# Gathering tokens for a mixture of experts: products with a selection matrix, or row transfers from device memory

## The chip, the cores and the metric

The kernel runs on one core of a Trainium2 chip. The metric is device time of one execution in microseconds (us). All data is float32.

## The reference

The program is a decoder trunk of two layers over 256 tokens of 1024 features. In each layer a mixer is followed by a LayerNorm, and then by a hierarchical mixture of experts and a second LayerNorm. Cut to what matters here:

```python
x = LN(alpha * x + mixer(x))                 # first LayerNorm of the layer
lg = x @ w_rg + b_rg                         # 4 group scores per token
le = x @ w_re + b_re                         # 32 expert scores
g  = argmax(lg);  two best experts inside g  # TOP_K = 2, with weights w
y[token] += w * ((silu(x @ w_gate[e]) * (x @ w_up[e])) @ w_down[e])
x = LN(alpha * x + y)                        # second LayerNorm of the layer
```

There are 32 experts with three weight matrices of 2 MB each in each layer, and 512 pairs of token and expert.

## The kernel before

Each engine has one program written out by hand, and semaphores order them. Weights stream through `ring`, nine slots of 2 MB. SP issues these loads. In a layer the ring holds experts 0 to 2 before the stage starts; after that the loads for expert e + 3 are issued one by one, gate and up when the products of expert e that read them are done (`gu_done`), down after `down_done`. Lines 305 to 308 are this loop.

Pairs are sorted by expert into 512 slots. Tile t is tokens 128t to 128t + 127. VectorE works out each pair's slot (L1488 to L1498), and then compares the slots with 0..511 (L1502, L1505). The result `pick[:, t, slot]` is 1 where a token of tile t goes to that slot. TensorE multiplies x by `pick`, which gives `xsT`: the tokens in slot order, features on the partitions. `x_every(t, c)` takes every eighth feature, beginning with c, as the stationary operand, because the expert weights come as `(p k) c -> p k c`: partition p holds rows 8p to 8p + 7. Slots 0 to 127 are gathered first (L723), and slots 128 to 511 in eight products of 384 columns, `gather(0)` to `gather(7)` (L730). `gather(0)` and `gather(1)` come before expert 0's gate and up products, and the others stand between its steps. ScalarE and VectorE take turns to copy the results out of PSUM.

An expert handles 64 slots from its first one on, the window `xw`, which GpSimd copies out of `xsT` (L404). `expert_in` makes the gate and up products (L741, L742) into `bank[4]`. ScalarE copies them to `gu` (L1064, L1072). `expert_turn` transposes them (L747), ScalarE applies the silu (L1068) and VectorE the product with up (L1522). `expert_down` makes the down products (L752, L753), ScalarE copies them to `yw` (L1076), and `expert_out` adds them to the tokens' rows in `bank[0..3]` with a selection matrix `sel` (L761) that VectorE makes (L1545, L1548). `rows` is made once per layer by L812 and two ScalarE copies (L1087): it holds each token's slots and weights as rows, and `select` needs it. `alpha_x(t)` (L818) starts the accumulation of a tile with alpha times x. The order on TensorE after expert 0's down products is `gather(6)`, `gather(7)`, slot rows, `alpha_x(0)`, `expert_in(1)`, `expert_turn(1)`, `alpha_x(1)`, `expert_down(1)`, `expert_in(2)`, `expert_out(0)`, `expert_turn(2)`, `expert_out(1)`, and then a loop over experts 3 to 29. A part for experts with more than 64 tokens stands behind an `If` near the end of each layer.

`keep_clock(n)` (L435) issues n products of the identity that nobody reads. One float32 product is two instructions in the trace; a transpose is one.

The first LayerNorm of a layer (`layernorm(0)` and `layernorm(2)`) subtracts and scales in place on `x_tok` (L1155) and then writes `x_tok` by halves of 512 features (L1162). The router's transposes (L442) wait for each half.

Of the kernel before, what the change touches and what calls it, by code (L numbers as in the profile page):

```python
# [46 lines left out]
C_ID, C_UP, C_ONE, C_CAUS, C_IOTA, C_EPS, C_ROW, C_ALPHA = 0, 128, 256, 384, 512, 1024, 1025, 1026  # L47
N_CONST = 1154
# [8 lines left out]
def program(nc, a, out):  # L57
# [3 lines left out]
    with ctx:  # L61
# [20 lines left out]
        mxi = sb("mxi", [1, 1], i32)  # L82
        small = sb("small", [128, 176])
# [6 lines left out]
        def w_(lo, n, parts=128, p0=0):  # L90
            return work[p0:p0 + parts, lo:lo + n]
# [10 lines left out]
        row = cst[:, C_ROW:C_ROW + 1]  # L102

# [25 lines left out]
        rt = w_(11776, 768)  # L129

# [38 lines left out]
            "gather_ps gather_act gather_dve rows_ps rows_evac offs_ready xw_ready gu_done gu_evac turn_done "  # L169
# [24 lines left out]
        GATHER = [0, 1, 7, 2, 3, 0, 1, 7]  # L194
# [17 lines left out]
        def x_every(t, c):  # L212

            return x_tok[:, t, :].rearrange("q (p k) -> q k p", k=KT)[:, c, :]
# [125 lines left out]
        def _(pool):  # L340
# [12 lines left out]
            for L in range(2):  # L353
# [42 lines left out]
                pool.wait_ge(S["gather_ps"], 10 * (L + 1))  # L396
                pool.wait_ge(S["gather_act"], 5 * (L + 1))
                pool.wait_ge(S["gather_dve"], 5 * (L + 1))
# [26 lines left out]
        def _(pe):  # L425
# [272 lines left out]
            def moe(L):  # L698
# [21 lines left out]
                pe.wait_ge(S["pick_ready"], 2 * L + 1)  # L720
                for c in range(KT):
                    for t in range(NT):
                        last = mm(bank[2 + c // 4][:, 128 * (c % 4):128 * (c % 4) + 128], x_every(t, c),  # L723
                                  pick[:, t, 0:128], start=(t == 0), stop=(t == NT - 1))
                    if c % 4 == 3:
                        last.then_inc(S["gather_ps"], 1)

                def gather(c):
                    for t in range(NT):
                        last = mm(bank[GATHER[c]][:, 0:384], x_every(t, c), pick[:, t, 128:512],  # L730
                                  start=(t == 0), stop=(t == NT - 1))
                    last.then_inc(S["gather_ps"], 1)
                pe.wait_ge(S["pick_ready"], 2 * L + 2)
                gather(0)
                gather(1)


# [54 lines left out]
                pe.wait_ge(S["gather_act"], 5 * L + 1)  # L792
                pe.wait_ge(S["gather_dve"], 5 * L + 1)
# [5 lines left out]
                pe.wait_ge(S["gather_act"], 5 * L + 2)  # L799
                gather(5)  # L800
                expert_down(0, 0, 0)
                pe.wait_ge(S["gather_dve"], 5 * L + 2)
                gather(6)
                pe.wait_ge(S["gather_act"], 5 * L + 3)
                gather(7)

                pe.wait_ge(S["gather_dve"], 5 * L + 3)
                pe.wait_ge(S["gather_act"], 5 * L + 4)
# [10 lines left out]
                pe.wait_ge(S["gather_dve"], 5 * L + 4)  # L819
                pe.wait_ge(S["gather_act"], 5 * (L + 1))  # L820
# [57 lines left out]
        def _(act):  # L878
# [11 lines left out]
            def layernorm(q):  # L890
                act.wait_ge(S["consts_loaded"], 16)
                for t in range(NT):
                    if t and q % 2 == 0:
                        evac_T(moe_xT, S["xT_ps"], 4 * q, S["xT_evac"], tiles=[0])
                    act.wait_ge(S["var_ready"], 2 * q + t + 1)
# [147 lines left out]
            def moe(L):  # L1043
                evac_T(moe_xT, S["xT_ps"], 8 * L, S["xT_evac"], tiles=[1])
                for t in range(NT):
# [10 lines left out]
                act.wait_ge(S["gather_ps"], 10 * L + 1)  # L1056
                fn(xsT[:, 0:4, 0:128], bank[2][:, :].rearrange("p (c s) -> p c s", c=4), ACT.Copy).then_inc(S["gather_act"], 1)

                def gathered(c):
                    act.wait_ge(S["gather_ps"], 10 * L + 3 + c)  # L1060
                    fn(xsT[:, c, 128:NSLOT], bank[GATHER[c]][:, 0:384], ACT.Copy).then_inc(S["gather_act"], 1)
# [8 lines left out]
                def gate_up_out(e):  # L1070
                    act.wait_ge(S["gu_done"], e + (NE * L + 1))
                    fn(gu.rearrange("q (c p) -> q p c", c=4), bank[4][:, :].rearrange("q (p c) -> q p c", c=4), ACT.Copy).then_inc(S["gu_evac"], 1)  # L1072
# [594 lines left out]
```

## Time and profile before

| | us |
|---|---|
| median of 3 runs | 1309.88 (1309.4 to 1310.24) |
| the profiled execution | 1309.95 |
| its span in the trace | 1308.2 |
| mean granted TensorE clock | 0.984 of full |

| engine | busy us | share of the span |
|---|---|---|
| TensorE products (PE) | 1201.2 | 92% |
| TensorE weight loads (PEld) | 548.0 | 42% |
| VectorE (DVE) | 283.8 | 22% |
| ScalarE (ACT) | 241.5 | 18% |
| GpSimd (POOL) | 78.3 | 6% |

Busy time is the time in which an engine had an instruction under way, and a pipelined product counts from its start to its modelled end. In the chain of waits a row's duration is the time that it holds the chain. SPq is SP's own queue. L numbers are lines of the kernel before.

### The profile page before, as it was taken

The page shows a single profiled execution, that of the slowest core. Times are in us where ns is not written, and L with a number is a line of the kernel's source. Part 1 is how long each engine was busy: PE and PEld are TensorE (multiplying, and loading weights), DVE is VectorE, ACT ScalarE, POOL GpSimd, SP SyncE. Part 2 cuts the span into 40 slices and gives each one's busy share as a digit, 9 for nine tenths or more (in the row PEclk, how much of TensorE's full clock was granted, in tenths as well). Part 3 has the DMA queues.
Part 4 walks back from the last instruction along what each step waited for, and adds up shares of the span by engine and source line. Part 5 has one row for each costly group of instructions (what it writes and reads, how often), then busy time and mean ns, then how long its engine had stood idle before and what let it go on. Part 6 is the DMA issues. An engine that isn't in the chain of part 4 may idle for free.

```text
span 1308.2 us, 14174 instructions
## 1 busy us (share of the span) xinstructions
PE 1201.2 (92%) x5380; PEld 548.0 (42%) x5380; DVE 283.8 (22%) x758; ACT 241.5 (18%) x486; POOL 78.3 (6%) x118
## 2 busy tenths in 40 slices
PE   7999999999988998887999899999999998999876
PEld 7867633333333333322446447733333333333322
DVE  3425211111111111103134735211111111111103
ACT  1301211111111111112124632211111111111111
POOL 0000000000000000000001430000000000000000
PEclk9999999999999999988999899999999999999988
DMA  9954478999999999999942025488999999999991
GB/s 357 412 235 161 192 322 374 427 430 426 431 427 430 427 427 430 426 424 379 249 167 109 1 101 226 168 335 359 428 429 429 428 429 427 429 427 430 427 428 40
DMA packets 49489, 444.95 MB, mean 340 GB/s; under 512 B 4000, under 2 KB 8320, under 8 KB 24880
## 3 DMA queue, kind: packets, MB, share of 16 engines
q1 hardware_dynamic: 47728, 439.43, 82.0%
q0 software_dynamic: 1584, 5.04, 1.1%
q8 instruction: 23, 0.38, 0.1%
q14 instruction: 10, 0.08, 0.0%
q10 hardware_dynamic: 144, 0.02, 0.0%
HBM read 443.43 MB, written 1.05 MB: 340 GB/s over the span
## 4 chain that ended last, share of the span: by engine, by line
PE 61%; DMA 30%; DVE 4%; ACT 2%; issue 2%; SPq 1%; POOL 0%; DVEq 0%; ACTq 0%
DMA ring<-in_l_expert_w_up 29%; PE bank L741 21%; PE bank L752 10%; PE bank L512 5%; PE bank L450 4%; PE bank L481 4%; PE bank L761 4%; PE bank L730 2%; PE bank L723 1%; ACT work L1076 1%; PE bank L472 1%; PE bank L634 1%; PE bank L435 1%; PE bank L603 1%; PE bank L742 1%
## 5 line engine op out<-in xcount | busy, mean ns | idle before, releaser
L741 PE MATMUL bank<-ring,work 128*64 128x512 f32 x1024 | 456.7, 599 | 60.5 <-DMA ring<-in_l_expert_w_up 48.6
L742 PE MATMUL bank<-ring,work 128*64 128x512 f32 x1024 | 457.5, 600 | 0.0
L741 PEld LDWEIGHTS bank<-ring,work 128*64 128x64 f32 x1024 | 136.2, 138 | 357.1 <-issue 343.8
L753 PE MATMUL bank<-ring,work 128*64 128x512 f32 x512 | 230.5, 593 | 0.0
L752 PE MATMUL bank<-ring,work 128*64 128x512 f32 x512 | 230.5, 593 | 0.0
L1072 ACT ACTIVATE work<-bank 128x512 f32<-128x512 f32 x62 | 67.1, 1082 | 614.8 <-PE bank L742 614.8
L1522 DVE TENSOR_TENSOR work<-work,bank 128x256 f32<-128x256 f32 x64 | 26.9, 421 | 665.6 <-ACT work L1068 665.6
L742 PEld LDWEIGHTS bank<-ring,work 128*64 128x64 f32 x1024 | 136.2, 138 | 0.0
L761 PE MATMUL bank<-work 64*128 64x512 f32 x512 | 127.2, 615 | 9.7 <-DVE work L1548 2.1
L752 PEld LDWEIGHTS bank<-ring,work 128*64 128x64 f32 x512 | 69.6, 137 | 140.0 <-issue 138.5
L404 POOL COPY work<-work 128x512 f32 x62 | 38.1, 615 | 889.6 <-PE bank L742 780.4
L1545 DVE SCALAR_TENSOR_TENSOR work<-work 128x256 f32<-128x256 f32 x128 | 56.4, 481 | 109.9 <-PE bank L761 109.8
L512 PE MATMUL bank<-ring,work 128*128 128x512 f32 x160 | 71.8, 607 | 0.7 <-ACT work L887 0.7
L753 PEld LDWEIGHTS bank<-ring,work 128*64 128x64 f32 x512 | 69.6, 137 | 0.0
L761 PEld LDWEIGHTS bank<-work 64*128 64x128 f32 x512 | 44.2, 186 | 57.3 <-issue 31.7
L1076 ACT ACTIVATE work<-bank 128x512 f32<-128x512 f32 x64 | 38.2, 597 | 148.6 <-PE bank L753 146.9
L450 PE MATMUL bank<-ring,work 128*128 128x512 f32 x128 | 56.4, 594 | 0.8 <-issue 0.8
L481 PE MATMUL bank<-work,ring 128*128 128x256 f32 x256 | 55.6, 379 | 0.0
L481 PEld LDWEIGHTS bank<-work,ring 128*128 128x128 f32 x256 | 48.6, 190 | 6.6
L747 PEld LDWEIGHTS bank<-cst,work 128*128 128x128 f32 x256 | 27.0, 141 | 53.0 <-issue 47.4
L512 PEld LDWEIGHTS bank<-ring,work 128*128 128x128 f32 x160 | 30.8, 195 | 38.3 <-issue 37.1
L747 PE MATMUL bank<-cst,work 128*128 128x128 f32 x256 | 41.9, 286 | 2.3 <-ACT work L1072 2.3
(237 smaller groups left out, 763.5 us busy)
## 6 DMA issues: line engine op xcount, KB each, us to landing
ring<-in_l_expert_w_gate SPq DMA_DIRECT2D x64, 2048.0 KB, 27.1
ring<-in_l_expert_w_up SPq DMA_DIRECT2D x64, 2048.0 KB, 31.4
ring<-in_l_expert_w_down SPq DMA_DIRECT2D x64, 2048.0 KB, 23.6
ring<-in_l_w_in SPq DMA_DIRECT2D x9, 2048.0 KB, 19.7
ring<-in_l_w_out SPq DMA_DIRECT2D x2, 2048.0 KB, 20.5
ring<-in_l_w_out SPq DMA_DIRECT2D x8, 512.0 KB, 17.5
ring<-in_l_w_in SPq DMA_DIRECT2D x2, 1024.0 KB, 8.7
work<-in_l_ln_g POOLq DMA_DIRECT2D x4, 512.0 KB, 9.0
```

The lines of the kernel that those rows point to most:

```text
L450: last = mm(resid(2 * L, t, h), src[t][:, k, :], w[:, k, :], start=(k == 0), stop=(k == KT - 1))
L481: last = mm(bank[2 * (u % 2) + m // 2][:, 256 * (m % 2):256 * (m % 2) + 256], w[:, k, 128 * m:128 * m + 128], xT0[:, k, :], start=(k == 0) ...
L512: last = mm(bank[2 * (c % 2) + t][:, :], xT1[:, k, 128 * t:128 * t + 128], w[:, k, :], start=(k == 0), stop=(k == KT - 1))
L741: mm(bank[4][0:64, :], window[:, k, :], wg[:, k, :], start=(k == 0), stop=(k == KT - 1))
L742: last = mm(bank[4][64:128, :], window[:, k, :], wu[:, k, :], start=(k == 0), stop=(k == KT - 1))
L747: last = tr(bank[5][:, 128 * c:128 * c + 128], gu[:, 128 * c:128 * c + 128], ident)
L752: mm(bank[6][0:64, :], hin[:, k, :], wd[:, k, 0:512], start=(k == 0), stop=(k == 3))
L753: last = mm(bank[6][64:128, :], hin[:, k, :], wd[:, k, 512:1024], start=(k == 0), stop=(k == 3))
L761: last = mm(bank[2 * t + h][:, :], sel[p, 128 * t:128 * t + 128], yw[p, :], start=False, stop=end, skip_group_check=extra)
L1072: fn(gu.rearrange("q (c p) -> q p c", c=4), bank[4][:, :].rearrange("q (p c) -> q p c", c=4), ACT.Copy).then_inc(S["gu_evac"], 1)
L1076: fn(yw, bank[6][:, :], ACT.Copy).then_inc(S["y_evac"], 1)
L1545: v.scalar_tensor_tensor(eq[c], rows[:, 0, c], colid[:, w, bass.ds(e, 1)], rows[:, 1, c], ALU.is_equal, ALU.mult).then_inc(s_eq, 1)
```

## The change

Features are put into the order that the experts' weights want once, by the first LayerNorm, and x goes to device memory. The tokens' rows come back by indirect transfers in slot order and are then transposed.

The parts are these:

- The first LayerNorm writes its centred values to scratch space, and the last step reads them and `b` with a stride of 8 elements and writes `x_tok` contiguously, "dealt": chunk k of 128 features holds features k, 8 + k, 16 + k and so on. The router weights are loaded in the matching order, and `alpha_x` reads `x_tok` back in the original order, with neighbouring columns 128 elements apart.
- ScalarE stores each tile of x to `x_rows` in device memory.
- Two small sets of products with the token numbers `tok` give the token of each slot, `toks`. After the first set come 6 filler products, after the second 26.
- GpSimd issues four indirect transfers, 128 rows of 4 KB each. TensorE transposes each set of rows (`turn_rows`), and ScalarE and VectorE copy one half each to `xsT`.
- `load_gb(L, 1)` moves behind the first window copy. ScalarE's copy to `gu` writes contiguously and reads PSUM with a stride. `expert_in(1)` moves ahead of the slot rows, and `alpha_x(0)` and `alpha_x(1)` move later.

```diff
+        toks = sb("toks", [128, NT * 2], i32)
+        x_rows = [nc.dram_tensor(f"x_rows{L}", (SEQ, D), f32).ap() for L in range(2)]
+        tok = cst[:, C_TOK:C_TOK + NT]
+        xg = [w_(lo, 1024) for lo in (4608, 9600, 10624, 8576)]
+        TURN = [(2, 3), (0, 7), (2, 3), (0, 7)]
-        def x_every(t, c):
-            return x_tok[:, t, :].rearrange("q (p k) -> q k p", k=KT)[:, c, :]
+        def dealt(x):
+            return x.rearrange("q (p k) -> q k p", k=KT)
...
# GpSimd
-                pool.dma_start(wr, a[f"wr{L}"].rearrange("(k p) n -> p k n", p=128)).then_inc(S["router_loaded"], 16)
+                pool.dma_start(wr, a[f"wr{L}"].rearrange("(p k) n -> p k n", p=128)).then_inc(S["router_loaded"], 16)
...
-                load_gb(L, 1)
-                pool.wait_ge(S["x_ready"], 4 * L + 2)
+                for t in range(NT):
+                    pool.wait_ge(S[f"x_stored{t}"], 16 * (L + 1))
+                for i in range(4):
+                    if i < 2:
+                        pool.wait_ge(S["toks_ready"], 2 * L + i + 1)
+                    pool.indirect_dma_start(xg[i], None, x_rows[L], bass.IndirectOffsetOnAxis(ap=toks[:, i:i + 1], axis=0)).then_inc(S[f"rows_in{i}"], 16)
...
                 window(1, S["xw_ready"])()
+                load_gb(L, 1)
...
# TensorE
-                pe.wait_ge(S["pick_ready"], 2 * L + 1)
-                for c in range(KT):
-                    for t in range(NT):
-                        last = mm(bank[2 + c // 4][:, 128 * (c % 4):128 * (c % 4) + 128], x_every(t, c),
-                                  pick[:, t, 0:128], start=(t == 0), stop=(t == NT - 1))
+                for part, tiles in enumerate(((0,), (1, 2, 3))):
+                    pe.wait_ge(S["pick_ready"], 2 * L + part + 1)
+                    for i in tiles:
+                        for t in range(NT):
+                            last = mm(bank[1][:, 128 + i:129 + i], pick[:, t, 128 * i:128 * i + 128], tok[:, t:t + 1],
+                                      start=(t == 0), stop=(t == NT - 1))
+                    last.then_inc(S["toks_ps"], 1)
+                    keep_clock((6, 26)[part])
+
+                def turn_rows(i):
+                    pe.wait_ge(S[f"rows_in{i}"], 16 * (L + 1))
+                    if i >= 2:
+                        pe.wait_ge(S["gather_act"], 4 * L + i - 1)
+                        pe.wait_ge(S["gather_dve"], 4 * L + i - 1)
+                    for hf in range(2):
+                        for c in range(4):
+                            last = tr(bank[TURN[i][hf]][:, 128 * c:128 * c + 128], xg[i][:, 512 * hf + 128 * c:512 * hf + 128 * c + 128], ident)
                         last.then_inc(S["gather_ps"], 1)
-                gather(0)
-                gather(1)
+                turn_rows(0)
...
                 gate_up(arrive(EXP_BASE[L], 0, KT), arrive(EXP_BASE[L] + 1, 0, KT), S["gu_done"], xsT[:, :, 0:WIN])
-                gather(2)
-                gather(3)
+                turn_rows(1)
+                turn_rows(2)
                 expert_turn(0)
-                gather(4)
-                gather(5)
+                turn_rows(3)
                 expert_down(0, 0, 0)
-                gather(6)
-                gather(7)
+                expert_in(1, 1, 0)
...
-                        mm(bank[2 * t + h][:, :], alpha, x_tok[:, t, 512 * h:512 * h + 512], start=True, stop=False)
+                        mm(bank[2 * t + h][:, :], alpha, x_tok[:, t, :].rearrange("q (k p) -> q p k", k=KT)[:, 64 * h:64 * h + 64, :],
+                           start=True, stop=False)
+                expert_turn(1)
                 alpha_x(0)
-                expert_in(1, 1, 0)
-                expert_turn(1)
+                expert_down(1, 1, 0)
+                expert_in(2, 2, 0)
                 pe.wait_ge(S["rows_evac"], 2 * (L + 1))
                 alpha_x(1)
-                expert_down(1, 1, 0)
-                expert_in(2, 2, 0)
                 expert_out(0)
...
# ScalarE
+                act.wait_ge(S["x_ready"], 4 * L + 2)
+                act.dma_start(x_rows[L][128:256, :], x_tok[:, 1, :]).then_inc(S["x_stored1"], 16)
...
+                def gathered(i):
+                    act.wait_ge(S["gather_ps"], 8 * L + 2 * i + 1)
+                    fn(xsT[:, 0:4, 128 * i:128 * i + 128], bank[TURN[i][0]][:, :].rearrange("p (c s) -> p c s", c=4), ACT.Copy).then_inc(S["gather_act"], 1)
                 gathered(0)
                 act.wait_ge(S["gu_done"], NE * L + 1)
-                fn(gu.rearrange("q (c p) -> q p c", c=4), bank[4][:, :].rearrange("q (p c) -> q p c", c=4), ACT.Copy).then_inc(S["gu_evac"], 1)
+                fn(gu.rearrange("q (c p) -> q c p", c=4), bank[4][:, :].rearrange("q (p c) -> q c p", c=4), ACT.Copy).then_inc(S["gu_evac"], 1)
+                gathered(1)
                 gathered(2)
...
# VectorE, LayerNorm (which == 0)
+                        ks = slice(4 * h, 4 * h + 4)
+                        v.scalar_tensor_tensor(xt[:, cs].rearrange("q (k p) -> q k p", k=4), dealt(centred)[:, ks, :], rstd[:, t:t + 1],
+                                               dealt(b)[:, ks, :], ALU.mult, ALU.add).then_inc(done, 1)
...
# VectorE, after picks(0, 128)
+                dve.wait_ge(S["toks_ps"], 2 * L + 1)
+                v.tensor_copy(toks[:, 0:1], bank[1][:, 128:129]).then_inc(S["toks_ready"], 1)
+                picks(128, NSLOT)
```

## Rows read from the trace of the kernel before

**Rows 1.** The page: span, and DMA share in 40 slices of 32.7 us.
```profile
span 1308.2 us, 14174 instructions
...
DMA  9954478999999999999942025488999999999991
```

**Rows 2.** Stretches of layer 0: busy time (instructions) per engine, clock, DMA share, GB/s.
```profile
core 0: us, PE busy (x) PEld busy (x) DVE busy (x) ACT busy (x) POOL busy (x), PEclk, DMA share, GB/s
124.00:146.00 22.00, 21.85 (x108) 16.19 (x107) 7.55 (x33) 1.59 (x6) 0.00 (x0) 1.00 0.00 1
193.00:199.00 6.00, 6.00 (x30) 1.90 (x27) 0.00 (x0) 1.14 (x2) 0.62 (x1) 1.00 0.35 147
199.00:304.00 105.00, 104.10 (x481) 35.63 (x481) 13.81 (x32) 16.31 (x24) 4.91 (x8) 1.00 1.00 423
```

**Rows 3.** SP's DMA issues by time: start us, duration us.
```profile
146.05 0.35 SPq L238 DMA_DIRECT2D ring<-in_l_expert_w_gate  x1
...
198.94 0.33 SPq L238 DMA_DIRECT2D ring<-in_l_expert_w_down  x1
...
537.56 0.42 SPq L238 DMA_DIRECT2D ring<-in_l_expert_w_up  x1
```

**Rows 4.** The chain of waits, by time: start us, us, what.
```profile
115.74 0.76 DVE x_tok L1162
...
116.55 0.66 PE bank L442 x4
...
125.44 2.76 PE bank L435 x24
...
128.22 7.90 PE bank L723 x32
...
145.85 2.90 PE bank L730 x8
...
158.39 1.78 PE bank L812 x16
...
160.17 1.72 PE bank L818 x4
...
168.95 1.06 ACT work L1072
...
170.71 1.72 PE bank L818 x4
...
182.88 1.94 PE bank L761 x8
...
186.46 1.99 PE bank L761 x8
...
569.99 4.61 issue
```

**Rows 5.** Groups by shape: xcount, busy us, mean ns, idle before.
```profile
L1302 DVE TENSOR_TENSOR work<-work 128x120 f32<-128x120 f32 x16 | 4.3, 346 | 0.1
...
L1496 DVE TENSOR_TENSOR work<-work 128x128 f32<-128x128 f32 x2 | 0.6, 292 | 0.1
...
L1072 ACT ACTIVATE work<-bank 128x512 f32<-128x512 f32 x62 | 67.1, 1082 | 614.8 <-PE bank L742 614.8
...
L1076 ACT ACTIVATE work<-bank 128x512 f32<-128x512 f32 x64 | 38.2, 597 | 148.6 <-PE bank L753 146.9 <-PE bank L761 1.7
```

**Rows 6.** DMA issues by kind: KB each, median us from issue to landing.
```profile
work<-in_l_ln_g POOLq DMA_DIRECT2D x4, 512.0 KB, 9.0
...
x_tok<-in_x SPq DMA_DIRECT2D x1, 1024.0 KB, 5.4
...
out<-x_tok SPq DMA_DIRECT2D x4, 256.0 KB, 2.0
...
work<-in_wr POOLq DMA_DIRECT2D x2, 144.0 KB, 11.6
```

**Rows 7.** All engines by time, around expert 0: start us, us, instruction.
```profile
128.87 1.15 DVE L1505 SCALAR_TENSOR_TENSOR work<-cst,slotw,work 128x384 f32<-128x384 f32 x2
...
138.77 0.64 PE L741 MATMUL bank<-ring,work 128*64 128x512 f32 x1
...
151.83 0.64 PE L752 MATMUL bank<-ring,work 128*64 128x512 f32 x1
```

More of the change, by code:

```diff
@@ L44 @@
 L1_COLS = [2, 3, 4, 0, 1]
-C_ID, C_UP, C_ONE, C_CAUS, C_IOTA, C_EPS, C_ROW, C_ALPHA = 0, 128, 256, 384, 512, 1024, 1025, 1026
-N_CONST = 1154
+C_ID, C_UP, C_ONE, C_CAUS, C_IOTA, C_EPS, C_ROW, C_ALPHA, C_TOK = 0, 128, 256, 384, 512, 1024, 1025, 1026, 1154
+N_CONST = 1156
 A_ROPE, A_CMPA, A_CMPM, A_OWN, N_ATT = 0, 128, 160, 192, 200
@@ L718, in moe @@
                 keep_clock(12)
-                pe.wait_ge(S["pick_ready"], 2 * L + 1)
-                for c in range(KT):
-                    for t in range(NT):
-                        last = mm(bank[2 + c // 4][:, 128 * (c % 4):128 * (c % 4) + 128], x_every(t, c),
-                                  pick[:, t, 0:128], start=(t == 0), stop=(t == NT - 1))
-                    if c % 4 == 3:
-                        last.then_inc(S["gather_ps"], 1)
[L728 to L733, printed above, removed]
-                gather(0)
-                gather(1)
+                for part, tiles in enumerate(((0,), (1, 2, 3))):
[14 more added lines that the diff above has]
+                            last = tr(bank[TURN[i][hf]][:, 128 * c:128 * c + 128], xg[i][:, 512 * hf + 128 * c:512 * hf + 128 * c + 128], ident)
+                        last.then_inc(S["gather_ps"], 1)
+                turn_rows(0)
                 def gate_up(wg, wu, s, window=xw):
@@ L894, in layernorm @@
                         evac_T(moe_xT, S["xT_ps"], 4 * q, S["xT_evac"], tiles=[0])
+                        act.wait_ge(S["x_ready"], 2 * q + 1)
+                        act.dma_start(x_rows[q // 2][0:128, :], x_tok[:, 0, :]).then_inc(S["x_stored0"], 16)
                     act.wait_ge(S["var_ready"], 2 * q + t + 1)
@@ L1082, in moe @@
                 gated(0)
-                gathered(4)
-                gathered(6)
+                gathered(3)
+                down_out(0)
+                gate_up_out(1)
                 for n in range(2):
@@ L1152, in layernorm @@
                     dve.wait_ge(S[("gb1_loaded", "gb2_loaded")[which]], 32 * (L + 1))
+                    centred = xt if which else w_(((4112, 5136), (6144, 4096))[L][t], 1024)
                     for h in range(2):
                         xs = x_tok[:, t, 512 * h:512 * h + 512]
-                        step(v.scalar_tensor_tensor(xs, bank[2 * t + h][:, :] if which else xs, mv[:, t, 0:1], g[:, 512 * h:512 * h + 512],
+                        step(v.scalar_tensor_tensor(centred[:, 512 * h:512 * h + 512], bank[2 * t + h][:, :] if which else xs, mv[:, t, 0:1], g[:, 512 * h:512 * h + 512],
                                                     ALU.subtract, ALU.mult))
@@ L1161, in layernorm @@
                         cs = slice(512 * h, 512 * h + 512)
-                        v.scalar_tensor_tensor(xt[:, cs], xt[:, cs], rstd[:, t:t + 1], b[:, cs],
-                                               ALU.mult, ALU.add).then_inc(S[("x_half", "x_ready")[h]], 1)
+                        done = S[("x_half", "x_ready")[h]]
+                        if which:
+                            v.scalar_tensor_tensor(xt[:, cs], xt[:, cs], rstd[:, t:t + 1], b[:, cs], ALU.mult, ALU.add).then_inc(done, 1)
+                            continue
+                        ks = slice(4 * h, 4 * h + 4)
+                        v.scalar_tensor_tensor(xt[:, cs].rearrange("q (k p) -> q k p", k=4), dealt(centred)[:, ks, :], rstd[:, t:t + 1],
+                                               dealt(b)[:, ks, :], ALU.mult, ALU.add).then_inc(done, 1)
             def mixer0():
@@ L1499, in moe, with picks @@
                 dve.wait_ge(S["slot_ready"], L + 1)
-                for lo, hi in ((0, 128), (128, NSLOT)):
+                def picks(lo, hi):
                     for t in range(NT):
@@ L1510, in moe @@
                             step(ins)
-                dve.wait_ge(S["gather_ps"], 10 * L + 2)
-                v.tensor_copy(xsT[:, 4:8, 0:128], bank[3][:, :].rearrange("p (c s) -> p c s", c=4)).then_inc(S["gather_dve"], 1)
+                picks(0, 128)
                 for w in range(NWIN):
                     step(v.tensor_scalar(offw[:, w, :], offs, float(WIN * w), float(NSLOT), ALU.add, ALU.min))
+                dve.wait_ge(S["toks_ps"], 2 * L + 1)
+                v.tensor_copy(toks[:, 0:1], bank[1][:, 128:129]).then_inc(S["toks_ready"], 1)
+                picks(128, NSLOT)
                 step(v.tensor_reduce(rt[:, 736:737], cnt, axis=AX.X, op=ALU.max))
                 settle()
+                dve.wait_ge(S["toks_ps"], 2 * L + 2)
+                v.tensor_copy(toks[:, 1:4], bank[1][:, 129:132]).then_inc(S["toks_ready"], 1)
                 step(v.tensor_copy(offi[0:1, :], offw[0:1].rearrange("p w e -> p (w e)")))
@@ L1522, in times_up @@
                     v.tensor_tensor(h, h, bank[5][:, :].rearrange("p (k u s) -> p k u s", k=4, u=2)[:, :, 1, :], ALU.mult).then_inc(s, 1)
-                for c in range(1, KT, 2):
-                    if c == 5:
+                for i in range(4):
+                    if i == 3:
                         dve.wait_ge(S["silu_done"], NE * L + 1)
                         times_up(hT, S["h_ready"])
-                    dve.wait_ge(S["gather_ps"], 10 * L + 3 + c)
-                    v.tensor_copy(xsT[:, c, 128:NSLOT], bank[GATHER[c]][:, 0:384]).then_inc(S["gather_dve"], 1)
+                    dve.wait_ge(S["gather_ps"], 8 * L + 2 * i + 2)
+                    v.tensor_copy(xsT[:, 4:8, 128 * i:128 * i + 128], bank[TURN[i][1]][:, :].rearrange("p (c s) -> p c s", c=4)).then_inc(S["gather_dve"], 1)
                 used = rt[:, 320:448].rearrange("p (w e) -> p w e", w=NWIN)
@@ L1604, in constants @@
     c[:, C_ROW] = i % WIN
+    for t in range(NT):
+        c[:, C_TOK + t] = i + 128 * t
     return c
```

32 lines of the change are left out of this document (9 added, 23 removed).

## The prediction

> **What bounds the kernel now.** I read the page first, then the DMA queue's issues, then the chain of waits inside layer 0's expert stage, then the groups by shape. The page says 1308.2 us of span; its slices show the DMA engines full during most of both expert stages and not at their start [rows 1]. In short stretches: from 124 to 146 us they move nothing, from 193 to 199 us they are 0.35 busy, from 199 us on they are full at 423 GB/s [rows 2]. The reader is to see where that full stretch begins. SP refills a ring slot only when the expert in it is used up: expert 3's gate weights are asked for at 146.05, when expert 0's gate and up products end, and expert 5's down weights at 198.94, when expert 2's down products end; expert 30's up weights are asked for at 537.56 [rows 3]. They land at 569.99 [rows 4]. Between 198.94 and 569.99 lie 75 loads of 2 MB (expert 5's down, experts 6 to 29, expert 30's gate and up), which at 423 GB/s [rows 2] is 372 us against the 371 that pass. So the end of a layer is a fixed distance from the moment TensorE finishes expert 2, and a microsecond won or lost before 198.94 arrives whole, once in each layer. Earlier loads have slack (the half-empty stretches); work inside the saturated stretch has none of its time on the path.
>
> The part to sum is therefore the chain of waits from the first gather product, 128.22, to the start of expert 3, 188.45 (end of the last scatter row, 186.46 + 1.99): 60.2 us, nearly all TensorE in order [rows 4]. Layer 1 repeats it at 817.08 to 877.2. The profiled execution took 1309.95 us, 1.75 around its span, and the median of the runs is 1309.88; I add to 1309.95.
>
> **Ahead of the gather.** The chain enters through tile 1's LayerNorm: two scale-and-shift instructions of 0.76 us, each followed by four transposes [rows 4]. They now read both operands 8 elements apart. The trace has a strided read of 120 elements (L1302, steps of 16) at 346 ns, against 292 ns for 128 contiguous ones (L1496) [rows 5]: some 0.5 ns an element more, 0.27 us for 512. Lower bound nothing, upper 0.5 each (twice that rate). I take 0.3 each, both on the path: +0.6. ScalarE's two stores of 128 rows stand in its queue ahead of exponentials that wait for VectorE; an issue on SP costs 0.33 to 0.42 [rows 3], hidden. The stores' data lands during routing: 256 KB to `out` takes 2.0 us [rows 6], and `load_gb(L, 1)` no longer runs beside them. It moves to after the first window, at about 156 us, where the queue has gaps. The router weights arrive in fewer, longer runs and are asked for 50 us before use: nothing.
>
> **From the picks to expert 0.** Removed: 32 products (7.90) and the first two of eight wider gathers; expert 0's products begin at 138.77, 10.55 after the picks [rows 4, 7]. Added, counted from the picks: four products of one column at 0.115 us per instruction (2.76 for 24), 0.5; VectorE's index copy ends at 0.8, then its wide picks, 1.9 (the two that end them take 1.15 [rows 7]), end at 2.7; TensorE's twelve further one-column products end at 4.1. Then come 26 filler products, 52 instructions, 6.0: TensorE is in order and reaches the first transposes of rows at 10.1, whether rows are there or not. Eight transposes (0.66 per four) 1.3, VectorE's copy 0.7 and gaps: expert 0 at 12.3. That is 1.75 later, with LayerNorm 2.35: 141.1.
>
> Row transfer 0 is issued 0.8 after the picks, so it may take 9.3 us before TensorE waits for it. No row shows an indirect transfer. Nearest: 1 MB by SP into an idle queue 5.4 us, 512 KB by GpSimd into a busy one 9.0 [rows 6]; the queue is idle here [rows 2]. I take 3.5 to 6, all hidden. Transfers 1 to 3 queue behind a second index wait at about 133.5 and are needed from 148.2. Behind those waits on GpSimd stand only the padding memset and the window copies, needed at 157. On this the Trainium skill ("DMA: Bandwidth & Descriptors", Anatomy of one DMA) fits 2.0 us plus bytes over 436 GB/s; as an estimate, 3.2 us a transfer, against 9.0 in the loaded row. By either, the sum is the same.
>
> **From expert 0 to expert 1.** Expert 0's products take 7.08, to 148.2 (now 138.77 to 145.85 [rows 4, 7]). Gathers 2 to 5 are replaced by rows 1, 2 and 3, 1.33 each, with the turn (0.66) between. ScalarE copies gate/up (1.08), rows 1, rows 2 as they come, loads its table and then does the silu; with VectorE's product the down weights can be used at 153.2, against 151.83 now [rows 7], TensorE idling 0.3. Down, 3.6: 156.8. Gathers 6 and 7 (2.9) are gone and expert 1 goes ahead of the slot rows (1.78) and of the first alpha product: it starts at 156.8, not 161.89, and ends at 163.85 against 168.95 [rows 4]. Here 5.1 us are won.
>
> ScalarE's gate/up copy now writes contiguously and reads PSUM 4 apart. Today it takes 1082 ns where the plain copy of the same size takes 597 [rows 5]. Between 0.6 and 2 us it is hidden: behind 2.7 us of transposes for expert 0, behind 3.4 us of down products in the loop. Past that it would cost its excess.
>
> **From expert 1 to expert 3.** Slot rows 1.8 to 165.6, turn to 166.3, alpha 0. Expert 1's down needs ScalarE's two slot copies, VectorE's first select and product: 168.2. Alpha 0 is 1.72 now [rows 4] and would end at 168.0. From expert 1's down (172.43 now, after alpha 1) to expert 3 is 16.0 in the trace; alpha 1 now falls inside it.
>
> The disputed price is alpha's. Its moving operand, 512 columns of x, is now read 128 elements apart. No row shows a strided moving operand. Bounds: 1.72 as now, or the rate of strided weights: the gather's 32 products, whose stationary x is read 8 apart, cost 0.247 us each where the filler costs 0.115 [rows 4], 2.15 times. TensorE takes a moving float32 column and a stationary one at the same pace (0.43 us for 512, 0.11 for 128). The write 128 apart on ScalarE costs 0.95 ns an element [rows 5], which over four instructions of 512 gives 3.7. So up to 3.9. I take 3.9, as both strided rows lie near double and L1302 lies above par too. Then down starts at 170.2, expert 3 at 170.2 + 16.0 + 3.9 = 190.1, against 188.45: **+1.7 per layer**, +3.4 in all. The Trainium skill ("SBUF — State Buffer", the note on cachelines under Door 1) says reads that cross to a new 16-byte line each time pay a penalty, so float32 may stride four at most: by that rule alpha and LayerNorm pay; without it they don't. The trace's weight loads agree with the rule, alpha's own operand is unseen.
>
> 1309.95 + 3.4 = 1313.35; stated as 1313.3 beside the median.
>
> **The rivals.**
> (B) Alpha's stride is free. The operand is streamed, unlike weights, so the row on weights need not bind it. Down then starts at 168.2, expert 3 at 168.2 + 16.0 + 1.7 = 185.9, 2.5 earlier per layer: 1304.9, faster. It decides from about 2.5 us per alpha product down: there the gain and the late start cancel.
> (C) The rows come late: an indirect transfer takes 12 us instead of under 9.3. TensorE waits 2.7 more, per layer, on top of the forecast: 1318.7. For it: GpSimd's two loads of 144 KB landed after 11.6 us, its 512 KB ones after 9.0. Against: they ran in a busy queue [rows 6].
> (D) Half a penalty: alpha at 2.6 us. Down at 168.9, expert 3 at 187.5, 0.95 earlier per layer: 1308.0, no change that shows.
> That the transfer is hidden anyway is part of the forecast: filler stands in the path in its place.
>
> **How the numbers follow.** A measurement of this kernel can tell about 0.2% (2.6 us) from no change. Forecast (A) 0.50, B 0.25, C 0.10, D 0.15. A with bounds: LayerNorm between 0 and 1.0 (-1.2, +0.8 over both layers), the silu wait and gaps 1 us either way per layer: 1311 to 1316.5. The range takes in B below and most of C above: 1304.5 to 1317.5; A's own is 1311 to 1316.5. Slower: A mostly and C, 0.54; same: D and the low edge of A, 0.19; faster: B, 0.27.
>
> **What would show it.** In the changed trace: the four alpha instructions near 0.98 us each (B: 0.43); expert 0's products starting at 141.1 with TensorE never waiting on row transfers (C: an idle stretch before the first transposes of rows); expert 1's ending at 163.9; the strided LayerNorm instructions at about 1.05 us; expert 5's down weights asked for at 200.6 and the queue full from there; expert 30's up weights landing 371 us later. The prediction is wrong if alpha's operand streams at par, if the indirect transfer outlasts the filler, or if the full stretch of the queue doesn't begin with expert 2's down products.

## The result, and the profile after

The changed kernel takes 1301.88 us (median of 5 runs, 1298.83 to 1303.21) against 1310.24 (median of 5, 1309.4 to 1312.47): ratio 0.9931, 95% interval 0.9914 to 0.9948. It is faster by 0.7%; I had forecast 1313.3, slower. The profiled execution took 1301.88, with a span of 1299.5 against 1308.2 [rows 1]. The page of the changed kernel, span and DMA share in 40 slices of 32.5 us:

```profile
span 1299.5 us, 14384 instructions
...
DMA  9954597999999999999962026597999999999992
```

SP's issues (start us, us) that answer to [rows 3], in the changed kernel: expert 3's gate, expert 5's down, expert 30's up.

```profile
151.68 0.35 SPq L243 DMA_DIRECT2D ring<-in_l_expert_w_gate  x1
...
202.34 0.33 SPq L243 DMA_DIRECT2D ring<-in_l_expert_w_down  x1
...
541.02 0.42 SPq L243 DMA_DIRECT2D ring<-in_l_expert_w_up  x1
```

Expert 5's down weights are asked for 3.4 us later than before (198.94), later even than I forecast (200.6). Expert 30's up weights land at 573.45, 371.1 us after that, as forecast and as before. So at the landing of expert 30's weights layer 0 is 3.5 us behind. The gain comes after it. Its chain of waits at that place (start us, us, what) ran before from 569.99 through 4.61 us of "issue" [rows 4]; here is the same place in the changed kernel:

```profile
541.02 32.43 DMA ring<-in_l_expert_w_up
573.45 0.14 issue
573.59 0.61 PE bank L752
574.20 0.04 PE bank L753
574.24 0.39 PE bank L752
```

The pause is gone. TensorE by time (start us, us, and in brackets how long it had stood idle and what ended that) has the whole of it, first before and then in the changed kernel:

```profile
574.60 1.09 PE L741 MATMUL bank<-ring,work 128*64 128x512 f32 x1 [5.96 <-issue]
```
```profile
573.59 0.61 PE L752 MATMUL bank<-ring,work 128*64 128x512 f32 x1 [1.49 <-DMA ring<-in_l_expert_w_up]
```

So TensorE stood still for 5.96 us before, and the last 4.61 of them lie behind the landing. In the kernel before the pause was followed by products at half clock. The first line below is a stretch of before just behind its pause, the second one of the changed kernel just behind the landing (stretch, then its length, and busy time of PE, PEld, DVE, ACT and POOL with instructions, granted clock, DMA share, GB/s):

```profile
575.00:580.00 5.00, 5.00 (x14) 1.57 (x12) 0.00 (x0) 0.00 (x0) 0.00 (x0) 0.50 1.03 433
```
```profile
574.00:580.00 6.00, 6.00 (x30) 2.50 (x28) 0.00 (x0) 0.00 (x0) 0.00 (x0) 1.00 1.01 426
```

At a granted clock of 0.50, the lower level of 1.2 GHz, 14 product instructions start in 5 us; at 1.00 (2.4 GHz), 30 in 6 us. The low clock comes with the pause. Each chain row of a product lasted 0.82 us there and lasts 0.39 here. Pause and slow products together: from the landing of expert 30's up weights to the end of the layer's last scatter 39.2 us before (569.99 to 609.21), 32.0 now (573.45 to 605.42). That is 7.2 us won. Layer 1 does the same: 38.0 before (1258.51 to 1296.48) and 32.1 now (1255.66 to 1287.79).

The account of the span, in us: layer 0 up to the landing +3.5, its end -7.2, layer 1 up to the landing +0.9, its end -5.8. With unrounded terms that makes -8.7, the difference of the spans.

The front of layer 0 in the changed kernel, by the chain (it answers to [rows 4]):

```profile
116.52 2.25 DVE x_tok L1175 x2
...
118.81 0.67 PE bank L451 x4
...
119.51 0.60 ACT work L891
...
120.25 2.62 PE bank L716 x16
122.87 6.23 PE bank L444 x32
...
129.91 2.76 PE bank L444 x24
132.67 0.55 PE bank L733 x4
...
136.80 5.91 PE bank L444 x52
142.71 0.45 PE bank L745 x4
...
144.41 0.61 PE bank L752
...
168.74 3.46 PE bank L824 x4
...
182.65 3.64 PE bank L824 x4
```

The picks are ready at about 132.6 instead of 128.22, expert 0's products start at 144.41 (138.77 before), and each alpha product has become 3.46 or 3.64 us where it took 1.72. The row L444 x32 is the filler behind the router's product: 6.23 us for 32 instructions, 0.195 each, where 0.115 is its rate at full clock (2.76 for 24). The stretches under it say why:

```profile
118.00:123.00 5.00, 3.79 (x25) 3.35 (x24) 0.92 (x4) 2.48 (x3) 0.00 (x0) 0.83 0.66 267
123.00:129.00 6.00, 6.00 (x34) 6.00 (x33) 4.37 (x33) 1.72 (x10) 0.00 (x0) 0.57 0.00 0
```

The clock is 0.83 and 0.57; in the kernel before it was 1.00 in both stretches.

### The profile page after: what moved, and what is told of

It is laid out like the page before. It is cut to its first block, busy times and chain, and to the rows that moved or that the text cites. A ratio compares the mean times of both kernels' runs of the same rounds, so it can differ in the third digit from the quotient of the medians.

```text
span 1299.5 us, 14384 instructions
## 1 busy us (share of the span) xinstructions
PE 1197.7 (92%) x5476; PEld 547.6 (42%) x5476; DVE 286.8 (22%) x760; ACT 210.1 (16%) x484; POOL 86.0 (7%) x126
## 4 chain that ended last, share of the span: by engine, by line
PE 61%; DMA 30%; DVE 4%; ACT 2%; issue 1%; SPq 1%; POOL 0%; DVEq 0%; ACTq 0%
DMA ring<-in_l_expert_w_up 30%; PE bank L752 21%; PE bank L763 10%; PE bank L521 5%; PE bank L459 4%; PE bank L490 4%; PE bank L772 4%; PE bank L444 2%; PE bank L481 1%; ACT work L1083 1%; PE bank L824 1%; PE bank L753 1%; PE bank L643 1%; PE bank L612 1%; SPq L243 1%
## 5 line engine op out<-in xcount | busy, mean ns | idle before, releaser
L1079 ACT ACTIVATE work<-bank 128x512 f32<-128x512 f32 x62 | 37.0, 597 | 602.5 <-PE bank L753 602.5
L1083 ACT ACTIVATE work<-bank 128x512 f32<-128x512 f32 x64 | 38.2, 597 | 192.5 <-PE bank L764 182.6
```

The costliest lines, as they stand in the source:

```text
L1083: fn(yw, bank[6][:, :], ACT.Copy).then_inc(S["y_evac"], 1)
```

## The experiments

**The question.** The gain stands in a place that the change doesn't touch. Just ahead of it TensorE passes an `If` (line 840 before): where an expert has more tokens than its window, it runs a long body, and with these inputs TensorE jumps over it. Counted in the built program, the jump passes 373 TensorE instructions that are never executed. The page has a DMA queue for instructions:

```profile
q8 instruction: 23, 0.38, 0.1%
```

That is 23 transfers and 0.38 MB, 16.5 KB each. TensorE's program has 5,897 instructions before, and 5,897 / 256 is 23, so I read the queue as TensorE's code in blocks of 256 instructions. Theory F (fetch): the pause is TensorE waiting for the block in which the jump ends. A jump of 373 instructions ends in the next block or in the one after it, as the instructions ahead of it have it. The count needs one constant that I fitted to the runs, the place where TensorE's program starts in its first block. With it the jump of layer 0 ended two blocks on before the change and one block on after it; in layer 1 too. (Constants from 34 to 59 instructions give every pause of the six kernels with the long body; no other does.) The change only added instructions ahead of the jump. The rival: the pause belongs to the change's own doings, to the DMA or to the end of the ring, and an unused body has no part in it.

The Trainium skill ("Runtime: NRT & Kernel Launch", Instruction fetch mechanics) says that code comes in 16 KiB blocks of 256 instructions, fetched ahead in sequence, and that a taken branch to a block outside the two at hand waits for a fetch. The traces agree with the block size (16.5 KB a transfer) and with the wait (4.3 to 4.8 us behind the landing each time).

**1. The kernel before, with 256 more waits at TensorE's start** (they become 128 instructions; nothing else differs).

```diff
-            pe.wait_ge(S["ident_loaded"], 16)
+            for _ in range(257):
+                pe.wait_ge(S["ident_loaded"], 16)
```

> The kernel before, with 128 wait instructions on an already signalled semaphore added ahead of TensorE's first transposes, where it idles some 4 us for x. Nothing else. Theory F (the pause after the If near the end of each layer is an instruction fetch, and depends on where TensorE's code lies): in steps of 256 instructions both jumps now land in code already held. Both pauses of about 4.5 us go, and with them the stretch at half clock behind each: 2 x 7.3 = 14 to 15 us less, about 1295.5. Rival G (the pause belongs to the schedule, such as a load that lands late or TensorE arriving early at the If): both pauses stay, 1310 to 1312.

Measured: 1310.48 us against 1309.9, ratio 1.0007 (0.9996 to 1.0019). The padding was not free: the chain has an "issue" of 10.36 us at the start, before the first product. With that cost, equal time means that some 10 us were won elsewhere. In layer 1 the pause is gone. In layer 0 it is gone from the jump, and a shorter one has come behind the next five product instructions:

```profile
580.00 0.14 issue
580.14 0.61 PE bank L741
...
580.79 0.39 PE bank L741
...
581.22 0.39 PE bank L741
581.61 2.95 issue
```

A miss in the number (1295.5 expected), and support for F in the place: moving code moves the pause. Between the end of the jump and this pause TensorE ran 11 instructions (a wait, five weight loads, five products). By F's count the jump ended 11 to 36 instructions ahead of the end of its block, so this is where the next block was needed.

**2. The same with 128 more waits (64 instructions).**

```diff
-            pe.wait_ge(S["ident_loaded"], 16)
+            for _ in range(129):
+                pe.wait_ge(S["ident_loaded"], 16)
```

> As the run with 128, with 64 wait instructions. Theory F: the shift frees layer 0's jump and leaves layer 1's outside what is held, so the pause goes in layer 0 and stays in layer 1: about 7 us less, 1303. Rival G: both stay, 1310 to 1311. A rival in which any added instruction helps (a changed start): both go, 1295.5.

Measured: 1307.37 where F had 1303, ratio 0.9978 (0.9968 to 0.9988), with 3.11 us of padding at the start that F's number left out. The profiled execution took 1310.38. F's count has layer 0's jump end in the near block and layer 1's in the far one, and so it is. Layer 0 in this kernel, and then its layer 1:

```profile
576.10 0.14 issue
576.23 0.61 PE bank L741
...
1259.01 4.33 issue
1263.34 1.08 PE bank L741
```

**3. The changed kernel with 216 more waits (108 instructions).** This should bring both pauses back.

```diff
-            pe.wait_ge(S["ident_loaded"], 16)
+            for _ in range(217):
+                pe.wait_ge(S["ident_loaded"], 16)
```

> The changed kernel, with 108 such wait instructions at the same place. Theory F: both jumps fall outside what is held, as in the kernel before; both pauses come back, 14 to 15 us more than the changed kernel, about 1316. That is 6 us more than the kernel before, and what the change costs by itself (3.4 later at expert 3 in layer 0). Rival G: no pause, 1300 to 1304.

Measured: 1323.35 where F had 1316, ratio 1.0107 (1.0088 to 1.0126), with padding of 7.77 us that F's number left out again. The padding and the 13.0 us that the two pauses cost make 20.8, against 21.5 measured over the changed kernel. Both pauses are back:

```profile
577.77 4.77 issue
582.54 1.08 PE bank L752
...
1267.33 4.33 issue
1271.66 1.09 PE bank L752
```

So F's forecasts for the six jumps of these three kernels, pause or no pause, all came true at the jump; its three times did not.

**4. The kernel before with alpha's operand strided**, one part of the change alone (the order of the features in alpha * x differs).

```diff
-mm(bank[2 * t + h][:, :], alpha, x_tok[:, t, 512 * h:512 * h + 512], ...)
+mm(bank[2 * t + h][:, :], alpha, x_tok[:, t, :].rearrange("q (k p) -> q p k", k=KT)[:, 64 * h:64 * h + 64, :], ...)
```

> The kernel before with alpha's moving operand alone read 128 elements apart; the columns of x enter the sum in another order, which changes the output and no instruction count. Forecast's term: each of the four instructions of an alpha product goes from 0.43 to 0.9 us, both products are on the chain: +3.5 us per layer, +7 in all, about 1317. Rival B (a streamed operand's stride is free): 1310.

Measured: 1318.41, ratio 1.0064 (1.0044 to 1.0084). The groups by shape (xcount, busy us, mean ns of one) have it at 1037 ns in this kernel, against 593 unstrided:

```profile
L818 PE MATMUL bank<-x_tok,cst 128*128 128x512 f32 x16 | 14.5, 1037 | 0.0
```

In the chain each product of four instructions is 3.46 or 3.45 us instead of 1.72: 3.5 us per layer, 7.0 in all, of 8.5 measured; the pauses stay, at 4.84 and 4.43 us.

**5 and 6. The overflow body made small, in the kernel before and in the changed one.** The three further windows of the body are now turns of a loop instead of being written out. It is still never executed.

```diff
-                        for n in ("gate_in", "up_in", "down_in"):
-                            pe.wait_ge(v[n], e * 16 + 16)
-                        for w in range(1, NWIN):
-                            c = e * (NWIN - 1) + w
+                        with pe.Fori(1, NWIN) as w:
+                            for n in ("gate_in", "up_in", "down_in"):
+                                pe.wait_ge(v[n], e * 16 + 16)
+                            c = pe.snap(e * (NWIN - 1) + w)
```

> The kernel before; on TensorE alone, the part behind the If for experts with more than 64 tokens is rolled into an inner loop over windows. It isn't executed with these inputs, and the code behind the If lies some 240 instructions nearer. Theory F (a jump past what is held waits for an instruction fetch): both pauses and the half clock behind them go, 14 to 15 us less than the kernel before, 1295. Nothing executed changes, so any other theory expects 1310.

> The changed kernel with the same rolled part. It had no pause, so theory F expects no change, 1300 to 1302, and that it is 5 to 7 us slower than the kernel before with the rolled part: the change by itself loses, by some 3 us a layer, as forecast (+3.4 in all) or somewhat more, since the router's fillers ran at half clock. A rival: the changed kernel is faster for a reason of its own as well; then it would stay level with or below the rolled kernel before.

Measured: before 1298.1 us, ratio 0.9908 (0.9893 to 0.9922); changed 1302.31, ratio 0.9938 (0.9924 to 0.9952). In the first, the queue for instructions and the chain behind expert 30's landing:

```profile
q8 instruction: 21, 0.34, 0.1%
```
```profile
537.17 32.46 DMA ring<-in_l_expert_w_up
569.63 0.14 issue
569.77 0.61 PE bank L741
```

Code that nobody runs was taken out, two block transfers fewer, and the kernel before is 11.8 us faster (F had 15), at nearly the same landing (569.63 against 569.99). Both traces hold the same 14,174 instructions, so no engine does anything else, and the rival can't give this gain. The pair also gives the change's own price, free of the pause: 1302.31 - 1298.1 = +4.2 us (the two ratios differ by 0.0030, each known to about 0.0015). I had forecast +3.4, and 5 to 7 ahead of this run.

The instruction queue shows the wait too. This is its row for the stretch from 570 to 574.5 us in the kernel before, inside the pause:

```profile
q8 instruction: 1, 0.02, 1.5%
```

Eight pauses were seen: the kernel before has two, experiments 3 and 4 two each, experiment 2 one, and experiment 1 the shorter one. In each of them one transfer of this queue starts, and TensorE's next product starts 2.6 to 2.7 us after it (2.3 in the shorter one). In all fourteen kernels the number of these transfers is TensorE's instruction count divided by 256, rounded down: 23 of 5,897 before, 21 of 5,419 with the short body, and 24 of 6,199 in experiment 3. In the changed kernel one also starts behind layer 0's jump, at 575.4, but there TensorE works on, as it already holds the block that it needs.

**7. Rows by indirect transfers with x in its own order.** This kernel keeps the row transfers and leaves the order of the features as it was: LayerNorm, router weights and alpha as in the kernel before, and the transposes of the rows pick every eighth feature.

```diff
-last = tr(bank[TURN[i][hf]][:, 128 * c:128 * c + 128], xg[i][:, 512 * hf + 128 * c:512 * hf + 128 * c + 128], ident)
+last = tr(bank[TURN[i][hf]][:, 128 * c:128 * c + 128], dealt(xg[i])[:, 4 * hf + c, :], ident)
```

> The changed kernel, rolled part, with x left in its original order: LayerNorm, router weights and alpha as in the kernel before, and the rows are dealt by the transposes, which take their stationary operand 8 apart. Per layer it saves 0.7 of LayerNorm, 3.5 of alpha and up to 2 of half-clock fillers, and pays 1 us on each set of row transposes, of which three are on the chain: 2.5 to 3 less a layer, 5 to 6 below the changed kernel with the rolled part, 1295 to 1296: level with the rolled kernel before. If strided weights cost transposes nothing it would be 1289.

Measured: 1293.38, ratio 0.9872 (0.9858 to 0.9886): below both kernels, and 4.7 us below number 5. It is also below the 1295 to 1296 expected with a price of 1 us for each set of strided transposes. That price isn't there. The row of twelve transposes on the chain, in the changed kernel (contiguous) and in this one (8 apart):

```profile
151.50 1.48 PE bank L745 x12
```
```profile
148.56 1.56 PE bank L745 x12
```

The prediction had taken strided weights to cost double, from the old gather's products. Here only the weight loads grow (192 ns for 141), and they stay hidden. Why the gather's products took twice as long as the fillers stays open.

**8. The changed kernel, small body, alpha's operand unstrided** (here too the order of alpha * x differs).

```diff
-mm(bank[2 * t + h][:, :], alpha, x_tok[:, t, :].rearrange("q (k p) -> q p k", k=KT)[:, 64 * h:64 * h + 64, :], ...)
+mm(bank[2 * t + h][:, :], alpha, x_tok[:, t, 512 * h:512 * h + 512], ...)
```

> The changed kernel, rolled part, with alpha's moving operand read contiguously, so that the features of x enter the sum in the dealt order and the output changes. Forecast's term for alpha is 3.5 us a layer (0.90 instead of 0.43 for each of eight instructions): 7 below the changed kernel with the rolled part. If part of it stood beside the wait for the slot copies and VectorE's select, it is 2 to 3 a layer, 4 to 6 in all.

Measured: 1294.26, ratio 0.9873 (0.9858 to 0.9887), 8.05 us below number 6. Without the stride the change would have been faster by itself: 1294.26 against 1298.1, 3.8 us. That is the side of my rival B.

**9. The changed kernel, small body, LayerNorm's last step unstrided** (the router's weights stay dealt, so the tokens are routed otherwise and the output differs).

```diff
-v.scalar_tensor_tensor(xt[:, cs].rearrange("q (k p) -> q k p", k=4), dealt(centred)[:, ks, :], rstd[:, t:t + 1],
-                       dealt(b)[:, ks, :], ALU.mult, ALU.add).then_inc(done, 1)
+v.scalar_tensor_tensor(xt[:, cs], centred[:, cs], rstd[:, t:t + 1], b[:, cs], ALU.mult, ALU.add).then_inc(done, 1)
```

> The changed kernel with the rolled overflow body, and LayerNorm's last step written in the order of the tokens' columns again; the router's weights stay dealt, so that the tokens are routed otherwise and the output differs; the number of instructions stays. The step falls from 1.115 to about 0.75 us each, two of them ahead of the router: -0.7 us per layer. Theory H (the router's fillers run at half clock because the transposes before them start later): they may be back at full clock, another -2 us per layer. With H 1302.3 - 5.4 = 1297; without it 1302.3 - 1.5 = 1301. Rival (the fillers' clock is unrelated to this wait, since the clock was lower in kernels with LayerNorm as before too): 1301.

Measured: 1299.15, ratio 0.9913 (0.9899 to 0.9926): 0.0025 below number 6, some 3.3 us, which lies between the two expectations. The step takes 748 ns again, and in this profile, of an execution that took 1295.32, the fillers of layer 0 ran at full clock (1.00 in both stretches). But number 10, with the same LayerNorm, had 0.75 and 0.92 there. So the fillers' clock is not settled by LayerNorm's stride alone; it stays open.

**10 and 11. Number 7 with 12 or with none of the 26 filler products behind the second index products.**

```diff
-                    keep_clock((6, 26)[part])
+                    keep_clock((6, 12)[part])      # and (6, 0) in number 11
```

> The kernel with plain column order, row transfers and the rolled overflow body, and 12 filler products instead of 26 behind the second set of index products. The fillers end some 3 us after the first rows have landed in the profile with 26. If they set the start of the row transposes, each layer starts its experts up to 3 us earlier, and with the fixed distance to the layer's end the sum is 1293.4 - 6 = 1287.5. Rival: the clock falls behind the shorter fillers, the transposes and expert 0's products run at half clock for a while, and the gain is 0 to 3 us: 1290 to 1293.

> The same with none of the 26 fillers there. TensorE then stands idle from the index products until the first rows land, which shows how long the indirect transfers leave it without work. If the wait of about 3 to 4 us costs the clock, the products behind it run at half clock and the time is no better than with 12 fillers, 1288 to 1292; if it does not, it is 1287.5.

Measured: 1287.39, ratio 0.9824 (0.981 to 0.9837), with 12; 1289.44, ratio 0.9836 (0.9822 to 0.9849), with none. Twelve fillers give the lowest median of this study, where 1287.5 was expected; the intervals of the two overlap. TensorE by time (start us, us) shows both sides, first with 12:

```profile
133.99 4.55 PE L444 MATMUL bank<-cst 128*128 128x128 f32 x24
138.38 1.05 PE L745 MATMUL bank<-cst,work 128*128 128x128 f32 x8
140.26 0.61 PE L752 MATMUL bank<-ring,work 128*64 128x512 f32 x1 [0.83 <-ACT work L1066]
```

and then with none:

```profile
132.25 1.50 PE L733 MATMUL bank<-cst,work 128*128 128x1 f32 x12 [0.64 <-DVE work L1518]
135.86 1.97 PE L745 MATMUL bank<-cst,work 128*128 128x128 f32 x8 [2.11 <-DMA work<-x_rows,toks]
138.66 1.08 PE L752 MATMUL bank<-ring,work 128*64 128x512 f32 x1 [0.83 <-issue]
```

Twelve filler products (24 instructions) themselves ran in part at the lower clock, 4.55 us where 2.76 is the rate at full clock, and the transposes behind them at full. Without fillers TensorE waits 2.11 us for the rows, and then the transposes take 1.97 instead of 1.05 and the products 1.08 instead of 0.61. Expert 0 starts 9.1 us behind the index products instead of 10.3, but its own slow products give that back: from the index products to its end it is 18.9 us without (129.56 to 148.42), and 17.4 with 12 (129.93 to 147.28).

**12. The kernel before, small body, with the change's copy of gate and up** (contiguous write, strided read, in all three places where it stands).

```diff
-fn(gu.rearrange("q (c p) -> q p c", c=4), bank[4][:, :].rearrange("q (p c) -> q p c", c=4), ACT.Copy)
+fn(gu.rearrange("q (c p) -> q c p", c=4), bank[4][:, :].rearrange("q (p c) -> q c p", c=4), ACT.Copy)
```

> The kernel before with the rolled overflow body, and the gate_up result's copy written contiguously instead of read contiguously, as the change has it. ScalarE's copy falls from 1082 to about 597 ns in all 33 experts of a layer. Theory: it lies beside TensorE's work or the weights' arrival, so the time does not change by more than 1 us per layer in the seven experts of the front: 1296 to 1298. Rival: the copy sets the start of the turn in the front experts, 0.5 us x 3 to 5 experts x 2 layers = 3 to 5 us: 1293 to 1295.

Measured: 1296.83, ratio 0.9899 (0.9884 to 0.9914) against 0.9908 for number 5, within the interval. The copy did fall, from 1082 ns:

```profile
L1072 ACT ACTIVATE work<-bank 128x512 f32<-128x512 f32 x62 | 37.0, 597 | 601.3 <-PE bank L742 601.3
```

That is 30 us of ScalarE's time, nearly all of it off the path: only expert 1's copy stood on the chain in the kernel before (1.06 us at 168.95 [rows 4]), and it is 0.61 us here. The interval doesn't rule out the 3 us that the rival began at.

## Why the prediction was wrong

**The step that failed** is "so the end of a layer is a fixed distance from the moment TensorE finishes expert 2". Up to the landing of expert 30's weights it held: 371.1 us, twice. Behind the landing it did not, since 4.61 us of "issue" stood there, and they depend on where TensorE's code lies. The row was in my hand [rows 4], and I used only its start. I asked no question of it: "issue" means that TensorE waited for nothing that the profile shows, here for longer than any product, and behind it the clock was at half. Added instructions had no price in my sum beyond their own duration. Yet they decide in which block a later jump ends. The price is 7.2 us in layer 0 and 5.8 in layer 1, 13.0 together, where my whole sum was 3.4. None of my rivals had it.

**The sum itself.** I forecast +1.7 per layer. Measured: +3.5 in layer 0 and +0.9 in layer 1, so +4.4 instead of +3.4; the pair with the small body says +4.2. By its steps:

- LayerNorm: +0.3 us for each instruction forecast, +0.37 measured (1.115 us each in layer 0, 0.75 unstrided). Right within the bounds.
- Ahead of the picks, layer 0 lost 4.4 us, not 0.6. Of these, 0.8 arose before the change's first instruction (the first instructions of that LayerNorm started at 113.31 instead of 112.52), 0.8 are LayerNorm's, and the rest, 2.8, is the router's product and its fillers at a lower clock. That was not in the forecast. In layer 1 the kernel before had slow fillers already (32 in 5.28 us), and from the end of layer 0 to the picks the changed one lost only 0.2 us.
- From the picks to expert 0: 12.3 forecast, 11.8 measured. The fillers set it, as I said: expert 0 waited for TensorE's own order, not for the rows.
- The indirect transfer: 3.5 to 6 us forecast and hidden; 5.1 measured (median of eight, above the prediction's estimate of 3.2), and TensorE never waited for it. Rival C had no part.
- Expert 1 ahead of alpha: its products ended at 166.4 where I had 163.9, which is the later picks (132.6 for my 128.8) less 1.3 that went better. From the picks to the request for expert 5's down weights I had 71.8 us; it was 69.7 in layer 0 and 71.3 in layer 1, where the 52 filler instructions took 7.54 us instead of 5.91.
- Alpha: 3.9 us forecast for four strided instructions, 3.46 and 3.64 measured. It costs 3.7 us per layer over the two products. Experiments 4 and 8 give it as +8.5 and -8.05 us for the kernel. Rivals B and D fall. The prediction let B and the late start cancel at about 2.5 us per alpha product; its own terms give (188.45 - 166.3 - 16.0) / 2 = 3.1. The Trainium skill ("SBUF — State Buffer", the note on cachelines) has a penalty for each step to a new 16-byte line, and this trace agrees for TensorE's moving operand: 1048 ns against 593.
- ScalarE's copy: hidden, as forecast; in the changed kernel no gate and up copy stands on the chain between the picks and expert 3.

So the direction of the change's own part was right (+4.2 by experiments 5 and 6), and the sign of the result came from the term that was missing. That the change's own part came out so near to +3.4 is partly luck: 2.8 us of it is the router's lower clock in layer 0, which the forecast didn't have, and the other steps together came out some 2 us better than forecast.

**What stays open.** Why the router's fillers run at half clock in some profiles and layers and not in others. Of the constant in F's count the runs show only that it fits; the shorter pause of experiment 1, 11 instructions behind the jump, fits its upper end. That TensorE's position counts, and not the sum of all engines' code, rests on that count, on the number of transfers, and on the three padded kernels, which padded TensorE alone.

## What to carry to other kernels

Before forecasting a change that adds or removes instructions on an engine, look for "issue" rows of some microseconds behind a forward jump. Here the engine was waiting for its own code, and edits ahead of it switched that wait on and off. Keep bodies that are seldom run short, as loops, so that the jump over them stays small; here that alone was worth 11.8 us. A change of data layout is best charged to the operation that pays least for it: with the interleave in the transposes of the rows (1.56 us for twelve instead of 1.48), what strided alpha and LayerNorm had cost was won back. Measure that price on each operation; the forecast carried it over from another one and was off.

## What the runs showed of the hardware that I had not expected

- A jump over 373 instructions kept TensorE idle for 4.3 to 4.8 us behind the weights' landing, and products at half clock behind that cost some 1.4 us (layer 1) to 2.8 us (layer 0) more, or it cost nothing, by the position of the code.
- Waits that are satisfied are not free on TensorE: 64, 108 and 128 instructions cost 3.11, 7.77 and 10.36 us at the start. Past the first 30 or so that is about 0.11 us each.
- A float32 moving operand read 128 elements apart takes 0.87 to 0.91 us for 512 columns, against 0.43.
- GpSimd spends 1.34 us on the first indirect transfer of a group and 0.94 to 0.97 on the next ones; 128 rows of 4 KB land after 5.1 us, in layer 0 with no weights moving beside them.
- 2.11 us of idle time ahead of the transposes in experiment 11 were followed by half clock until expert 0's products were nearly half done (one every 0.85 us until 144.0, every 0.43 after).
